# The mixing attention's high and low output tiles made on GpSimd instead of ScalarE and VectorE

## What was changed

For pairs 0 to 4 of each layer, GpSimd copies the scaled pair from `sq` into `h_hi` and subtracts it into `h_lo`. ScalarE and VectorE do this for pair 5 alone. VectorE's scaling of pair n now waits for the low part, not the high part, of pair n-2, and ScalarE's high part of pair 5 first waits for GpSimd's low part of pair 4.

```diff
--- before.py
+++ after.py
@@ -517,6 +517,14 @@
                     pool.wait_ge(rstd_ready, count(rstd_ready, layer, 1))
                     pool.memset(gate_r[:, :].bitcast(F32), 0.0).then_inc(gate_zeroed, 1)
 
+                    for pair in range(MIX_PAIRS - 1):
+                        tile = mix_head(2 * pair)["tile"]
+                        pool.wait_ge(mix_scaled, count(mix_scaled, layer, pair + 1))
+                        pool.tensor_copy(h_hi[:, tile, :], sq[:, pair % 2, :]).then_inc(mix_at["out_hi"], 1)
+                        pool.wait_ge(mix_at["out_hi"], count(mix_at["out_hi"], layer, pair + 1))
+                        pool.tensor_tensor(h_lo[:, tile, :], sq[:, pair % 2, :], h_hi[:, tile, :].bitcast(F32), ALU.subtract)\
+                            .then_inc(mix_at["out_lo"], 1)
+
             @block.tensor
             def _(pe):
                 pe.wait_ge(fixed_set, 2)
@@ -1146,6 +1154,7 @@
 
                     def pair_hi(pair):
 
+                        act.wait_ge(mix_at["out_lo"], count(mix_at["out_lo"], layer, pair))
                         act.wait_ge(mix_scaled, count(mix_scaled, layer, pair + 1))
                         act.activation(h_hi[:, mix_head(2 * pair)["tile"], :], sq[:, pair % 2, :], ACT.Copy)\
                            .then_inc(mix_at["out_hi"], 1)
@@ -1185,8 +1194,8 @@
                             pair_exp(s)
                         if s == 1:
                             ml_output_hi(1)
-                        if t >= 1 and t % TB == 0:
-                            pair_hi(t // TB - 1)
+                        if t == PAIR_STEPS:
+                            pair_hi(MIX_PAIRS - 1)
 
                     def post(name, plan, y, col, between=None):
 
@@ -1579,7 +1588,7 @@
                         dve.wait_ge(mix_at["out"], count(mix_at["out"], layer, pair + 1))
                         dve.wait_ge(mix_spread_copied, count(mix_spread_copied, layer, pair + 1))
                         if pair >= 2:
-                            dve.wait_ge(mix_at["out_hi"], count(mix_at["out_hi"], layer, pair - 1))
+                            dve.wait_ge(mix_at["out_lo"], count(mix_at["out_lo"], layer, pair - 1))
                         done(dve.tensor_tensor(sq[:, pair % 2, :], outs[pair % 2][:, :], rstd[:, :], ALU.mult), mix_scaled)
 
                     def pair_lo(pair):
@@ -1626,8 +1635,8 @@
                         t = s - PAIR_LAG
                         if t >= 1 and t % TB == 0:
                             pair_scale(t // TB - 1)
-                        if t >= 2 and t % TB == 1:
-                            pair_lo(t // TB - 1)
+                        if t == PAIR_STEPS + 1:
+                            pair_lo(MIX_PAIRS - 1)
 
                     dve.wait_ge(mem_loaded, count(mem_loaded, layer, 16))
                     mem_norm = (KT, tiles(mem), G_MEM, tiles(m_hi), tiles(m_lo))
```

## The program it belongs to

```python
def causal_block_attention(q, k, v, scale):
    ...
    def one(args):
        ...
        p = jax.nn.softmax(s, axis=-1)
        return jnp.einsum('bhqk,bkhd->bqhd', p.astype(v.dtype), v)
...
    for l in range(DEPTH):
        ...
        y_a = mla_mixer(...)
        y_b = mlstm_mixer(...)
        y_c = dilated_swa_mixer(...)
        y = jnp.concatenate([y_a, y_b, y_c], axis=-1) @ w_out[l]
```

## The kernel as it stood

| what | before |
|---|---|
| time, median of 3 (lowest to highest) | 1696.82 us (1694.28 to 1698.57) |
| the profiled execution: time / span | 1691.17 us / 1689.3 us |
| PE busy | 1595.3 us (94%) |
| DVE busy | 911.9 us (54%) |
| ACT busy | 733.1 us (43%) |
| POOL busy | 1.3 us (0%), 6 instructions |
| chain that ended last | PE 86%, DVE 7%, ACT 4%, issue 3% |

### Its profile

The page is one execution under the profiler, slowest core; times in us unless marked ns, Lnnn a source line. Parts: engine busy times, 40 slices in busy tenths (PEclk is TensorE's granted clock), DMA queues, the critical chain, the costliest instruction groups (busy, mean ns, idle before and its releaser), DMA issues.

```text
span 1689.3 us, 19237 instructions
## 1 busy us (share of the span) xinstructions
PE 1595.3 (94%) x7372; PEld 1241.1 (73%) x7372; DVE 911.9 (54%) x1418; ACT 733.1 (43%) x1246; POOL 1.3 (0%) x6
## 2 busy tenths in 40 slices
PE   6999989999999999999989989898999999999996
PEld 5775558876768888888767655687767888888884
DVE  5766644855365555532287666458354755555223
ACT  5534654534344444432245355455254444444221
POOL 0000000000000000000000000000000000000000
PEclk9999999999999999999999999999999999999998
DMA  6320013440212333333213200225303133333321
GB/s 227 113 75 25 1 50 101 150 125 25 88 50 87 100 100 101 100 111 100 87 51 97 78 13 1 86 89 162 113 13 100 40 101 101 102 103 102 104 73 50
DMA packets 38539, 143.48 MB, mean 85 GB/s; under 512 B 4272, under 2 KB 4400, under 8 KB 37936
## 3 DMA queue, kind: packets, MB, share of 16 engines
q1 hardware_dynamic: 38448, 142.25, 26.5%
HBM read 140.13 MB, written 2.10 MB: 84 GB/s over the span
## 4 chain that ended last, share of the span: by engine, by line
PE 86%; DVE 7%; ACT 4%; issue 3%; DMA 0%; SPq 0%; DVEq 0%; ACTq 0%
PE bank L526 25%; PE bank L528 24%; PE bank L527 24%; PE bank L776 2%; PE bank L861 2%; PE bank L804 2%; PE bank L851 1%; PE bank L792 1%; PE bank L718 1%; DVE x L1367 1%; DVE tn_x L1332 1%; PE bank L707 1%; PE bank L573 1%; DVE acc L1273 1%; DVE h_lo L1337 1%
## 5 line engine op out<-in xcount | busy, mean ns | idle before, releaser
L526 PE MATMUL bank<-h_hi,w_hi 128*128 128x512 f32 x1312 | 522.4, 398 | 35.3 <-DVE h_lo L1279 16.5
L1292 DVE TENSOR_TENSOR w_lo<-raw,w_hi 128x1024 fp32r<-128x1024 f32 x254 | 310.3, 1225 | 431.3 <-ACT w_hi L921 429.1
L528 PE MATMUL bank<-h_hi,w_lo 128*128 128x512 f32 x1312 | 513.6, 391 | 0.0
L527 PE MATMUL bank<-h_lo,w_hi 128*128 128x512 f32 x1312 | 513.4, 391 | 0.0
L921 ACT ACTIVATE w_hi<-raw 128x1024 fp32r<-128x1024 f32 x254 | 265.9, 1050 | 189.1 <-PE bank L528 178.5
L526 PEld LDWEIGHTS bank<-h_hi,w_hi 128*128 128x128 f32 x1312 | 247.9, 189 | 103.8 <-issue 23.2
L527 PEld LDWEIGHTS bank<-h_lo,w_hi 128*128 128x128 f32 x1312 | 248.4, 189 | 53.1 <-issue 2.4
L528 PEld LDWEIGHTS bank<-h_hi,w_lo 128*128 128x128 f32 x1312 | 248.0, 189 | 52.3
L527 PE MATMUL bank<-a_lo,w_hi 128*128 128x512 f32 x352 | 136.9, 389 | 0.0
L526 PE MATMUL bank<-a_hi,w_hi 128*128 128x512 f32 x352 | 136.9, 389 | 0.0
L528 PE MATMUL bank<-a_hi,w_lo 128*128 128x512 f32 x352 | 136.9, 389 | 0.0
(11 more groups left out here) (208 smaller groups left out, 1856.4 us busy)
## 6 DMA issues: line engine op xcount, KB each, us to landing
raw<-w_in SPq DMA_DIRECT2D x254, 512.0 KB, 3.6
x<-x_in SPq DMA_DIRECT2D x4, 512.0 KB, 8.1
mem<-mem_in SPq DMA_DIRECT2D x2, 1024.0 KB, 4.9
out<-x SPq DMA_DIRECT2D x4, 512.0 KB, 2.6
consts<-c_in SPq DMA_DIRECT2D x1, 1600.0 KB, 13.1
mem_sq<-mem_in SPq DMA_DIRECT2D x1, 1024.0 KB, 5.9
gains<-g_in SPq DMA_DIRECT2D x1, 80.0 KB, 3.6
```

The costliest lines, as they stand in the source:

```text
L526: pe.matmul(out_ap, l_hi, r_hi, start=start, stop=False)
L527: pe.matmul(out_ap, l_hi, r_lo, start=False, stop=False)
L528: return pe.matmul(out_ap, l_lo, r_hi, start=False, stop=stop)
L1292: dve.tensor_tensor(w_lo[:, s, :], raw[:, s, :], w_hi[:, s, :].bitcast(F32), ALU.subtract)\
```

## On the chip

Change in run time: -0.29%.

| | before | after |
|---|---|---|
| time, median (lowest to highest) | 1696.08 us (1693.76 to 1698.57), 7 runs | 1690.73 us (1689.31 to 1692.1), 7 runs |
| the profiled execution: time / span | 1691.17 / 1689.3 us | 1689.31 / 1687.5 us |
| PE busy | 1595.3 us | 1596.0 us |
| DVE busy, instructions | 911.9 us, 1418 | 905.6 us, 1408 |
| ACT busy, instructions | 733.1 us, 1246 | 727.8 us, 1236 |

The ratio after to before is 0.9971, 95% interval 0.9960 to 0.9983. The kernel got faster by about 5.4 us, and the predicted 1696.0 us with its range from 1692.5 us missed it. The spans of the two profiled executions differ by only 1.8 us.

What follows compares the result with a forecast made beforehand. The prediction took TensorE to bound most of a pair, with short handovers through ScalarE and VectorE between its bursts. Nothing from latent pairs and about 1 us from dilated pairs gave 1696.0 us, range 1692.5 to 1700.0.

Steps and rivals of the forecast that it cites:

- That no high or low part delays TensorE while a latent pair is being made: Mixing attention, four latent pairs: no moved part delays anything TensorE waits for, so nothing is gained there.
- The sizes for the two dilated pairs: While dilated pairs are made, TensorE is lighter: at most 2.1 us, about 1 us in all counted.
- the first place in each layer: First time the chain passes the high part in a layer, 0.52 us: about 0.4 us gained.
- The second place: Second time the chain passes the high part in a layer, 0.52 us: almost nothing gained.
- the 0.3% that was given as most likely: Whole kernel: a time within 0.3% of before, chance 0.83.
- GpSimd was quick enough: Ten tiles on GpSimd fit between pairs over 10 us apart, even at several times 0.53 us per operation.
- The handover of the last pair to the output projection: The last pair, whose high and low parts TensorE really waits for, is unchanged.
- The way to a slower kernel: GpSimd's shared memory access slows VectorE's masks and copy, about 0.6 us in each of ten pairs: 1703 us; slower by over 0.3%: 0.11.

Runs made afterwards that it cites:

- the second trace of the changed kernel: The changed kernel run once more, unchanged, on the same chip as the kernel before again: 1690.89 us, ratio 0.9973; its profiled execution took 1690.87 us.

## Looking back

### Why the prediction was wrong

The prediction was 1696.0 us, about 1 us faster than before and within 0.3% of it; the kernel takes 1690.7 us, 5.4 us less by the medians. The direction was right and the sum too small, by two causes of about equal size. By the steps alone the kernel would have taken about 1694.1 us (an estimate: 1696.8 less 2.7), inside the predicted range but with more than twice the predicted gain; time at TensorE's lower clock, which was not in the sum, took it out of the range.

**The main cause of the measured outcome**, as far as the order of work goes, is that VectorE no longer makes the low part of a finished pair ahead of the masks and the copy that TensorE waits for, once TensorE's own load is light. It is worth 2.7 us. The steps from one value product to the next show it: 11.21, 10.41 and 9.92 us before in layer 1, 10.70, 9.92 and 9.63 us after, 1.29 us, and 1.42 us in layer 0. With only the low parts moved to GpSimd the first two of these steps shrink fully and the third not; with only the high parts moved the third shrinks by 0.22 us and the first two not. (The kernel took 1691.2 us, 0.9963 of before, with the low parts alone moved, and 1694.9 us, 0.9976, with the high parts alone; both times hold a share of clock beside the steps.) The other half, about 2.7 us, is less time at TensorE's 1.2 GHz level. That it is there is shown; why the change brings it is open.

**That no high or low part delays TensorE while a latent pair is being made: the step that failed first.** The prediction looked at an early pair, where it holds: the steps there are 11.7 us before and after, and the freed time on ScalarE turned into idle time, 0.18 us becoming 0.69 us. But it carried that over to all four latent pairs. The tile of the third pair is finished while the scores of the first dilated pair, with one matmul instead of two, are already being made. There the low part, 0.68 us on VectorE, held up VectorE's next copy, and TensorE paused in the middle of eight transposes. This step gave 0.5 us a layer, 1.0 us in all, where 0 was counted. A stage is bounded by what TensorE does at that moment, not by the pair whose tile is being finished.

**The sizes for the two dilated pairs: too small, and the first given to the wrong part.** The prediction saw the high part on the chain of waits twice in a layer with 0.52 us, took 2 x 2 x 0.52 = 2.1 us as an upper bound, and counted about 0.4 us for the first place in each layer and almost nothing for the second. The bound held: the two places gave 1.7 us in both layers. But the first gave 0.5 us a layer, and by the low part: in the kernel with only the low parts moved the high part stayed on the chain with 0.52 us, and the step was already as short as in the full change. The chain names one of two ways of nearly equal length, and the low part was on the other one. The second place gave 0.29 us in layer 1 (0.22 us with the high parts alone moved) and 0.42 us in layer 0, where almost nothing was counted.

**The clock was not in the sum: the largest term left out.** The other half of the 5.4 us is time at TensorE's 1.2 GHz level. In a typical trace of the kernel before, 1696.3 us, the last pair's value product took 4.54 us at half clock; in a typical trace of the changed kernel, 1690.9 us, it took 2.37 us at full clock. With the time around it that is 2.7 us. The kernel before took 6.17 us from that product to the output projection in a trace without the low stretch, and 8.45 us in the one with it. Over 48 runs of before and 17 of the change the mean granted clock was 0.9882 and 0.9906, worth 2.9 us at 1.2 us for each 0.001. The profiled execution of before that the prediction read took 1691.17 us, lower than any of the three timed runs beside it (1694.28 to 1698.57 us), and had no low stretch there. That gap of 5.7 us to its own median was in the table, and it should have said that the median contains something which the trace does not. Why the chip lowers the clock less often in the changed kernel was not settled. How busy TensorE was just before doesn't tell the traces apart: from 235 to 240 us it was busy for 3.34 of 5 us in the trace of before with the fall, for 3.06 us in the trace of before without it, and for 3.68 us in the second trace of the changed kernel, also without it.

**What held.** The gain, 0.29%, is within the 0.3% that was given as most likely. GpSimd was quick enough: 0.61 and 1.27 us for a tile. The handover of the last pair to the output projection stayed as it was, 6.17 us before and 6.24 us after with the clock high. The way to a slower kernel, contention on VectorE while GpSimd works, did not happen: the masks that overlap GpSimd's subtraction took 0.69 us, as before.

### What to carry to other kernels

An instruction nobody waits for still costs time when it stands, in its engine's order, ahead of one that TensorE waits for; look for it in each stage by itself. Where one pipeline runs into a lighter one, go by what the engines do at that moment and not by which tile is being finished. A piece on the chain of waits is worth its length only if no second way is nearly as long: the high part of 0.52 us stayed on it and the step was as short as without it. Set the profiled execution's own time and clock beside the median before reading a sum from it; where they differ by as much as the effect in question (here 1691.2 against 1696.8 us), the trace can't tell it.

### What the runs showed of the hardware that was not expected

The same kernel took between 1690.13 and 1699.34 us in 19 runs of one series, and the mean granted clock of the runs, 0.992 to 0.986, goes with it at about 1.2 us for each 0.001. Two traces of it, with the same steps between the value products of layer 1, had spans of 1689.3 and 1694.5 us. With the change the low level came less often, with a median clock of 0.988 before and 0.991 in the later runs after, although the change leaves everything that TensorE computes as it was. GpSimd's conversion of a 128x512 tile to fp32r took 0.61 us, about the same as ScalarE's 0.62 us.
